# Key and value projections as plain fp32 matmuls in two halves of 64 tokens, and a weight ring of 14 slots

## The chip, the cores and the metric

The kernel runs on all 8 cores of one Trainium2 chip. Every core runs the same program on its own 64 of the 256 tokens and on one half of the output columns, so two cores share a group of tokens. Nothing passes between cores. The metric is the time of one execution in microseconds (us), as the slowest core gives it; lower is better. The profile is of one execution, and its rows are those of core 0, the slowest there, unless a row names another core. Die 0 holds cores 0 to 3 and die 1 cores 4 to 7.

## The reference

One decoder layer: a root-mean-square norm, one wide input projection, two attention mixers in parallel (NSA with compressed, selected and window keys; DSA with top-k keys), a gated merge, an output projection with residual, and a gated per-layer embedding. All tensors are float32. What the change touches is the part of the input projection that gives keys and values:

```python
def reference(...):
    h = _rms(x, norm_g[i])                      # 256 x 2048
    proj = h @ w_in[i]                          # 2048 x 11368
    (nq, nkc, nvc, nks, nvs, nkw, nvw, ng, nz,
     dq, dk, dv, iq, ik, iw, dz, mg_nsa, mg_dsa) = jnp.split(proj, split_points, axis=-1)
    ...
    y = jax.nn.sigmoid(mg_nsa) * (o_nsa @ w_up_nsa[i]) + jax.nn.sigmoid(mg_dsa) * (o_dsa @ w_up_dsa[i])
    x = x + y @ w_out[i]
    x = x + (p[i] @ w_ple_proj[i]) * jax.nn.sigmoid(_rms(x, ple_norm_g[i]) @ w_ple_gate[i])
```

Keys and values are needed for all 256 tokens on every core, the other columns only for the core's own 64. They come in four pairs of 512 columns: (nkc, nvc), (nks, nvs), (dk, dv) and (nkw, nvw).

## The kernel before, in words

**The stream of weights.** The weights come from HBM as 143 chunks, numbered in the order in which TensorE uses them. A chunk is 128 partitions by 2048 float32, 1 MB; only the first (`small`) and the last (`ga`, `gb`) are smaller. They lie in blocks: small, iq, nq, **kc**, nz, mg0, **ks**, c1, c2, dq, **dk**, dz, **kw**, mg1, mg2, mg3, then the up projections (un, ud), out0, out1, ple, ga and gb. SyncE issues the loads in this order (L293 to L300), most of them as pairs of 2 MB, into a ring of `RING` = 12 slots in SBUF. Before a load of `n` chunks from chunk `c` it waits until TensorE has used `c + n - 12` chunks (`chunk_used`), and all later loads stand behind this one in SyncE's queue.

**Blocks for the core's own tokens.** `own` (L887) multiplies `h_own`, 128 by 64 for each of 16 k tiles, as the stationary operand with 512 columns. It does so twice for each k tile: columns of the first group go to output partitions 0 to 63, those of the second to 64 to 127. That makes 4 matmuls for a chunk and 32 for a block of 8 chunks. Small work of other parts (transposes, index scores, attention) stands between the chunks of such blocks; attention stands between those of mg1 to mg3.

**The four key blocks.** `every` (L906 to L908) works on all 256 tokens as two tiles of 128 (`TT` = 2) and on 4 chunks of 4 k tiles. Each operand is split into a high and a low part of type fp32r. ScalarE rounds a chunk into `w_hi` (L427, two buffers) and VectorE subtracts into `w_lo` (L722, one slot beside each ring slot); the activations are split once (`hT_hi`, `hT_lo`). For each k tile and each tile of tokens three matmuls of 128 by 128 stationary and 512 columns follow: high by high, low by high and high by low. That makes 24 matmuls for a chunk and 96 for a block. TensorE waits for `w_split`, which VectorE raises; ScalarE waits for the chunk to land and for the buffer of `w_hi` that TensorE is to give back.

**What sets the order.** Everything is written out by hand: each engine runs its list in order and waits on semaphores. On ScalarE and VectorE the splits stand between the evacuations and norms of the blocks around them.

Of the kernel before, what the change touches and what calls it, by code (L numbers as in the profile page):

```python
# [20 lines left out]
F32, F32R = mybir.dt.float32, mybir.dt.float32r  # L21
ALU = mybir.AluOpType
# [3 lines left out]
P = 128  # L26
D = 2048
T = 256
TT = T // P
# [42 lines left out]
RING = 12  # L72
# [21 lines left out]
SPLIT = {name: KEY_CHUNKS * n for n, name in enumerate(KEY_BLOCKS)}  # L94
HI = 2
# [20 lines left out]
def build(nc, x_t, vec_d, p_t, w2_d, w_small, w_stream, w_gate, w_ple, out):  # L116
    ctx = ExitStack()

    def sb(name, shape, stack=None, dtype=F32):
        return (stack or ctx).enter_context(nc.sbuf_tensor(name, shape, dtype))  # L120

    def sem(name):
        return ctx.enter_context(nc.semaphore(name))

    with ctx:
        with ExitStack() as raw:
            ring = sb("ring", [P, RING, CHUNK], raw)

        w_lo = sb("w_lo", [P, RING, CHUNK], None, F32R)
# [58 lines left out]
        with ExitStack() as early:  # L188

            hT_lo = sb("hT_lo", [P, KD, T], early, F32R)  # L190
            h_own = sb("h_own", [P, KD, OWN], early)
# [6 lines left out]

        with ExitStack() as early:
            hT_hi = sb("hT_hi", [P, KD, T], early, F32R)  # L200
        prob = sb("prob", [P, 3, T])
        probT = sb("probT", [P, 3, TT, P])
        oT = sb("oT", [P, 2, HEADS, OWN])
        mg_t = [sb(f"mg_t{n}", [P, N]) for n in (1, 2, 3)]
# [14 lines left out]
        w_hi = sb("w_hi", [P, HI, CHUNK], None, F32R)  # L219
# [31 lines left out]
        h_hi, h_split, w_rounded, w_split = (sem(n) for n in ("h_hi", "h_split", "w_rounded", "w_split"))  # L251
# [144 lines left out]
        def _(act):  # L396
# [21 lines left out]
            def high_parts(name, chunks):  # L418

                for i in chunks:  # L420
                    c, n = START[name] + i, SPLIT[name] + i
                    slot, count = LANDING[c]
                    act.wait_ge(landed[slot], count)
                    if n >= HI:
                        before = KEY_BLOCKS[(n - HI) // KEY_CHUNKS]
                        act.wait_ge(chunk_used, START[before] + (n - HI) % KEY_CHUNKS + 1)
                    s.activation(w_hi[:, i % HI, :], ring[:, c % RING, :], ACT.Copy).then_inc(w_rounded, 1)  # L427

# [46 lines left out]
            for c in range(4):  # L475
                kts = slice(4 * c, 4 * c + 4)
                s.activation(hT_hi[:, kts, :], hT[:, kts, :], ACT.Copy).then_inc(h_hi, 1)
# [13 lines left out]
            high_parts("kc", (0, 1))  # L491
            block_out("nq", [(q_nat[0][:, :, :], 0, N, HG)])
            high_parts("kc", (2, 3))
# [12 lines left out]
            high_parts("ks", (0, 1))  # L506
# [3 lines left out]
            high_parts("ks", (2, 3))  # L510
# [14 lines left out]
            high_parts("dk", (0, 1))  # L525
            block_out("dq", [(q_nat[1][:, :, :], 0, N, HG)])
            high_parts("dk", (2, 3))
# [4 lines left out]
            high_parts("kw", (0, 1))  # L532
            gate_path(1, "dz")
            high_parts("kw", (2, 3))
# [48 lines left out]
        def _(dve):  # L583
# [75 lines left out]
            for c in range(4):  # L659
                kts = slice(4 * c, 4 * c + 4)  # L660
                dve.wait_ge(h_hi, c + 1)
# [55 lines left out]
            def low_parts(name, chunks):  # L717

                for i in chunks:
                    dve.wait_ge(w_rounded, SPLIT[name] + i + 1)  # L720
# [4 lines left out]
            low_parts("kc", (0, 1))  # L725
            q_normed(0, "nq")
            low_parts("kc", (2, 3))
# [17 lines left out]
            low_parts("ks", range(KEY_CHUNKS))  # L745
# [10 lines left out]
            low_parts("dk", (0, 1))  # L756
            q_normed(1, "dq")
            low_parts("dk", (2, 3))
            k_normed(DSA, "dk")
            low_parts("kw", (0, 1))  # L760
            z_gated(1, "dz")
            low_parts("kw", (2, 3))
# [96 lines left out]
        def _(pe):  # L859
# [35 lines left out]
            def every(name, hook=None):  # L895

                o = [acc_free(name, t) for t in range(TT)]
                pe.wait_ge(h_split, 4)
                for i in range(KEY_CHUNKS):
                    pe.wait_ge(w_split, SPLIT[name] + i + 1)  # L900
                    slot = (START[name] + i) % RING
# [353 lines left out]
```

## Time and profile before

| | |
|---|---|
| median of 3 runs | 446.84 us (446.79 to 447.51) |
| the profiled execution | 449.06 us |
| its span on core 0, first to last instruction | 447.2 us |
| spans of the 8 cores | 442.2 to 447.2 us |
| TensorE matmul busy | 400.7 us, 90% |
| TensorE weight loads busy | 205.7 us, 46% |
| VectorE, ScalarE busy | 111.2 us and 86.9 us |
| moved by DMA | 147.55 MB, mean 330 GB/s |

In the profile PE is TensorE's matmuls, PEld its weight loads, DVE VectorE, ACT ScalarE, POOL GpSimd and SP SyncE. PEclk is the clock granted to TensorE as a share of full speed, so 1.00 is 2.4 GHz and 0.50 is 1.2 GHz. DMA is the mean busy share of the 16 DMA engines. A float32 matmul of the program has two MATMUL records in the trace, one of fp32r has one. Records of neighbouring matmuls overlap, so their rate is read from the distance of their starts or from the busy time of a whole stretch, not from the mean of one record.

### The profile page before, as it was taken

To read this page: it belongs to the slowest core of one execution; us is meant where nothing else is said; L and a number is where in the kernel's file an instruction comes from. 1 tells how busy PE (TensorE), PEld (TensorE's weight loads), DVE (VectorE), ACT (ScalarE), POOL (GpSimd) and SP (SyncE) were. 2 spreads that over 40 slices of the span, in tenths; PEclk is the share of its full clock that TensorE was granted. 3 is DMA by queue.
4 is the path that set the end of the run, shared out by engine and by line. 5 is a ranking of instruction groups with operands and counts; after the bars stand their busy time and mean duration, and the time that the engine had idled before them with its cause. 6 is when DMAs were issued, how large, how long until landed. Compare 5 with 4: busy or idle time off the path is not lost.

```text
span 447.2 us, 4622 instructions; the slowest of 8 cores (442.2 to 447.2 us)
## 1 busy us (share of the span) xinstructions
PE 400.7 (90%) x1965; PEld 205.7 (46%) x1965; DVE 111.2 (25%) x231; ACT 86.9 (19%) x151; POOL 18.6 (4%) x49
## 2 busy tenths in 40 slices
PE   0699997999999999989999999999999979785865
PEld 0694332885335874247834883434443323222223
DVE  5905105563004311025214221222221101010101
ACT  5504014111122311132214212230321000000000
POOL 3001000100400001001010001000000000000010
PEclk9998887788888888877888888888999998899999
DMA  8999999999999999999999987999999999999995
GB/s 237 335 340 338 338 336 336 352 336 340 334 337 344 341 340 343 338 346 339 353 330 350 346 286 254 321 328 345 346 331 349 341 341 346 347 344 341 335 320 192
DMA packets 12869, 147.55 MB, mean 330 GB/s; under 512 B 1584, under 2 KB 1968, under 8 KB 4400
## 3 DMA queue, kind: packets, MB, share of 16 engines
q1 hardware_dynamic: 12336, 146.84, 96.8%
q10 hardware_dynamic: 512, 0.42, 0.4%
q8 instruction: 15, 0.25, 0.2%
q14 instruction: 6, 0.05, 0.0%
HBM read 146.99 MB, written 0.26 MB: 329 GB/s over the span
## 4 chain that ended last, share of the span: by engine, by line
PE 68%; DMA 27%; DVE 2%; ACT 1%; issue 1%; SPq 0%; DVEq 0%
PE acc L887 33%; DMA ring<-in_w_stream 11%; PE acc L906 8%; PE acc L907 8%; PE acc L908 8%; DMA ring<-in_w_ple 7%; DMA ring<-in_w_gate 5%; PE acc L942 3%; DMA ring<-in_w_small 3%; PE aux_s L1059 3%; PE aux_t L931 2%; PE acc L922 1%; DVE w_lo L722 1%; ACT w_hi L427 1%; PE acc L949 1%
## 5 line engine op out<-in xcount | busy, mean ns | idle before, releaser
L887 PE MATMUL acc<-ring,h_own 128*64 128x512 f32 x576 | 155.0, 691 | 0.7 <-DMA ring<-in_w_stream 0.7
L887 PEld LDWEIGHTS acc<-ring,h_own 128*64 128x64 f32 x576 | 43.1, 153 | 88.7 <-issue 85.3
L906 PE MATMUL acc<-w_hi,hT_hi 128*128 128x512 f32 x128 | 57.2, 447 | 5.1 <-DVE w_lo L722 5.1
L907 PE MATMUL acc<-w_hi,hT_lo 128*128 128x512 f32 x128 | 56.4, 441 | 0.0
L908 PE MATMUL acc<-w_lo,hT_hi 128*128 128x512 f32 x128 | 56.4, 441 | 0.0
L722 DVE TENSOR_TENSOR w_lo<-ring,w_hi 128x2048 fp32r<-128x2048 f32 x16 | 36.6, 2292 | 60.5 <-ACT w_hi L427 60.5
L887 PE MATMUL acc<-ring,yT 128*64 128x512 f32 x128 | 32.2, 647 | 10.8 <-DMA ring<-in_w_stream 10.8
L427 ACT ACTIVATE w_hi<-ring 128x2048 fp32r<-128x2048 f32 x16 | 30.5, 1913 | 58.1 <-PE acc L908 39.3
L906 PEld LDWEIGHTS acc<-w_hi,hT_hi 128*128 128x128 f32 x128 | 28.6, 223 | 14.9 <-issue 9.2
L887 PE MATMUL acc<-ring,oT 128*64 128x512 f32 x128 | 28.9, 605 | 3.2 <-DMA ring<-in_w_stream 3.2
L908 PEld LDWEIGHTS acc<-w_lo,hT_hi 128*128 128x128 f32 x128 | 28.5, 223 | 5.8
L907 PEld LDWEIGHTS acc<-w_hi,hT_lo 128*128 128x128 f32 x128 | 28.5, 223 | 5.6
L942 PE MATMUL acc<-ring,hT 128*128 128x64 f32 x64 | 13.9, 422 | 15.4 <-DMA ring<-in_w_small 15.4
L887 PEld LDWEIGHTS acc<-ring,yT 128*64 128x64 f32 x128 | 9.3, 148 | 31.2 <-issue 16.0
L887 PE MATMUL acc<-ring,x2T 128*64 128x384 f32 (+1 forms) x128 | 16.3, 388 | 7.3 <-DMA ring<-in_w_gate 7.2
L942 PEld LDWEIGHTS acc<-ring,hT 128*128 128x128 f32 x64 | 13.7, 332 | 15.4 <-DMA ring<-in_w_small 15.4
L887 PEld LDWEIGHTS acc<-ring,oT 128*64 128x64 f32 x128 | 8.9, 137 | 21.7 <-issue 16.7
L887 PEld LDWEIGHTS acc<-ring,x2T 128*64 128x64 f32 x128 | 7.5, 136 | 15.7 <-DMA ring<-in_w_gate 8.3
L818 DVE SCALAR_TENSOR_TENSOR mg_t<-mg_t,acc 128x512 f32<-128x512 f32 x4 | 2.8, 689 | 32.1 <-PE acc L887 32.1
L829 DVE TENSOR_SCALAR x<-acc 128x512 f32<-128x512 f32 x2 | 1.4, 692 | 35.6 <-PE acc L887 35.6
L703 DVE TENSOR_TENSOR junk<-k_nat 128x512 f32<-128x512 f32 x3 | 2.1, 693 | 30.9 <-ACT v_nat L415 30.9
L543 ACT ACTIVATE prob<-prob,neg_mx 128x256 f32<-128x256 f32 x12 | 6.0, 498 | 14.6 <-DVE neg_mx L777 14.6
(192 smaller groups left out, 247.7 us busy)
## 6 DMA issues: line engine op xcount, KB each, us to landing
ring<-in_w_stream SPq DMA_DIRECT2D x63, 2048.0 KB, 20.4
ring<-in_w_gate SPq DMA_DIRECT2D x8, 768.0 KB, 28.9
hT<-in_x_t SPq DMA_DIRECT2D x4, 512.0 KB, 7.7
ring<-in_w_stream SPq DMA_DIRECT2D x2, 1024.0 KB, 23.2
ring<-in_w_gate SPq DMA_DIRECT2D x3, 512.0 KB, 25.0
ring<-in_w_ple SPq DMA_DIRECT2D x1, 1024.0 KB, 32.4
ring<-in_w_small SPq DMA_DIRECT2D x1, 832.0 KB, 12.7
ring<-in_w_gate SPq DMA_DIRECT2D x2, 256.0 KB, 21.4
```

The costliest lines, as they stand in the source:

```text
L427: s.activation(w_hi[:, i % HI, :], ring[:, c % RING, :], ACT.Copy).then_inc(w_rounded, 1)
L543: s.activation(prob[:, br, :], prob[:, br, :], ACT.Exp, bias=neg_mx[:, br:br + 1], accum_out=rowsum[:, br + 1 if br < 2 else 3:br + 2 if b ...
L722: v.tensor_tensor(w_lo[:, slot, :], ring[:, slot, :], w_hi[:, i % HI, :].bitcast(F32), ALU.subtract).then_inc(w_split, 1)
L887: e = mm.matmul(o[half * OWN:(half + 1) * OWN, 0:width], src[:, kt, :], w[:, (2 * k + half) * width:(2 * k + half + 1) * width], start=(kt ...
L906: mm.matmul(o[t][:, :], high, w_hi[:, i % HI, cols], start=(kt == 0), stop=False)
L907: mm.matmul(o[t][:, :], low, w_hi[:, i % HI, cols], start=False, stop=False)
L908: e = mm.matmul(o[t][:, :], high, w_lo[:, slot, cols], start=False, stop=(kt == KD - 1))
L922: e = mm.matmul(o[tile * NBP:(tile + 1) * NBP, 0:HID], xf[:, kv, pos, :], w[:, k * HID:(k + 1) * HID], start=(pos < 4), stop=(pos >= CLEN ...
L931: e = mm.transpose(aux[b][0:w, at:at + rows], src, ident[0:rows, 0:rows])
L942: mm.matmul(o[:, t * ID:(t + 1) * ID], hT[:, kt, t * P:(t + 1) * P], w[:, kt * SMALL:kt * SMALL + ID], start=(kt == 0), stop=(kt == KD - 1))
L949: e = mm.matmul(o[half * OWN:(half + 1) * OWN, TT * ID:TT * ID + SMALL_OWN], h_own[:, kt, :], w[:, at:at + SMALL_OWN], start=(kt == 0), st ...
L1059: e = mm.matmul(aux[b][half * OWN:(half + 1) * OWN, out_cols], stationary[:, half * OWN:(half + 1) * OWN], moving[half], start=starts[0], ...
```

## The change

The split is gone: `w_hi`, `w_lo`, `hT_hi`, `hT_lo`, the functions `high_parts` and `low_parts` with their 16 calls each, and four semaphores. The key blocks multiply the ring's float32 chunks by float32 `hT` directly. Each tile of 128 tokens is taken as two halves of 64, the first half's result going to output partitions 0 to 63 and the second's to 64 to 127 of the same bank. That makes 4 matmuls for a k tile, 16 for a chunk and 64 for a block. TensorE now waits for the landing of a chunk itself. The ring has 14 slots. Some buffers moved in SBUF.

```diff
-RING = 12
+RING = 14
...
-        w_lo = sb("w_lo", [P, RING, CHUNK], None, F32R)
...
-            def high_parts(name, chunks):
...
-                    s.activation(w_hi[:, i % HI, :], ring[:, c % RING, :], ACT.Copy).then_inc(w_rounded, 1)
...
-            for c in range(4):
-                kts = slice(4 * c, 4 * c + 4)
-                s.activation(hT_hi[:, kts, :], hT[:, kts, :], ACT.Copy).then_inc(h_hi, 1)
...
-                v.tensor_tensor(hT_lo[:, kts, :], hT[:, kts, :], hT_hi[:, kts, :].bitcast(F32),
-                                ALU.subtract).then_inc(h_split, 1)
...
-                    v.tensor_tensor(w_lo[:, slot, :], ring[:, slot, :], w_hi[:, i % HI, :].bitcast(F32),
-                                    ALU.subtract).then_inc(w_split, 1)
...
             def every(name, hook=None):
 
                 o = [acc_free(name, t) for t in range(TT)]
-                pe.wait_ge(h_split, 4)
                 for i in range(KEY_CHUNKS):
-                    pe.wait_ge(w_split, SPLIT[name] + i + 1)
-                    slot = (START[name] + i) % RING
+                    w = chunk(START[name] + i)
                     for k in range(4):
-                        kt, cols = 4 * i + k, slice(k * N, (k + 1) * N)
+                        kt = 4 * i + k
                         for t in range(TT):
-                            high, low = (h[:, kt, t * P:(t + 1) * P] for h in (hT_hi, hT_lo))
-                            mm.matmul(o[t][:, :], high, w_hi[:, i % HI, cols], start=(kt == 0), stop=False)
-                            mm.matmul(o[t][:, :], low, w_hi[:, i % HI, cols], start=False, stop=False)
-                            e = mm.matmul(o[t][:, :], high, w_lo[:, slot, cols], start=False, stop=(kt == KD - 1))
+                            for half in range(2):
+                                at = t * P + half * OWN
+                                e = mm.matmul(o[t][half * OWN:(half + 1) * OWN, :], hT[:, kt, at:at + OWN],
+                                              w[:, k * N:(k + 1) * N], start=(kt == 0), stop=(kt == KD - 1))
                     e.then_inc(chunk_used, 1)
```

TensorE from the middle of nz through mg0 (the 52 matmuls on `h_own`) and the block ks to the compression `xf`, before:

```order
L931 MATMUL aux_o<-ident,kcv 128x128 x4
L887 MATMUL acc<-ring,h_own 64x512 x52
L906 MATMUL acc<-w_hi,hT_hi 128x512
L907 MATMUL acc<-w_hi,hT_lo 128x512
L908 MATMUL acc<-w_lo,hT_hi 128x512
```

The same place of the changed kernel, up to and with the compression:

```order
L874 MATMUL aux_o<-ident,kcv 128x128 x4
L832 MATMUL acc<-ring,h_own 64x512 x52
L850 MATMUL acc<-ring,hT 64x512 x64
L865 MATMUL acc<-ring,xf 32x256 x64
L832 MATMUL acc<-ring,h_own 64x512 x4
```

The three rows L906 to L908 stand 32 times in a row before, 96 matmuls; 64 matmuls of one kind take their place, with nothing before, between or behind them moved.

ScalarE from the gate of nz to the keys of ks, before (`mg_t` is the merge gate of mg0):

```order
L434 ACTIVATE z_gate<-acc,half_rstd_x 128x512
L427 ACTIVATE w_hi<-ring 128x2048 x2
L504 ACTIVATE mg_t<-acc,half_rstd_x 128x512
L427 ACTIVATE w_hi<-ring 128x2048 x2
L415 ACTIVATE k_nat<-acc,rstd 128x256
```

And of the changed kernel:

```order
L411 ACTIVATE z_gate<-acc,half_rstd_x 128x512
L476 ACTIVATE mg_t<-acc,half_rstd_x 128x512
L403 ACTIVATE k_nat<-acc,rstd 128x256
L403 ACTIVATE v_nat<-acc,rstd 128x256
L403 ACTIVATE k_nat<-acc,rstd 128x256
```

Only the roundings have left; the evacuations keep their order.

## Rows read from the trace of the kernel before

**Rows 1.** The page's slices, 11.2 us each: TensorE, its clock, DMA
```profile
PE   0699997999999999989999999999999979785865
PEclk9998887788888888877888888888999998899999
DMA  8999999999999999999999987999999999999995
GB/s 237 335 340 338 338 336 336 352 336 340 334 337 344 341 340 343 338 346 339 353 330 350 346 286 254 321 328 345 346 331 349 341 341 346 347 344 341 335 320 192
```
**Rows 2.** The chain that ended last, from 340 us: start, us, what
```profile
354.46 26.55 DMA ring<-in_w_stream
...
384.75 32.33 DMA ring<-in_w_ple
417.08 24.59 DMA ring<-in_w_gate
441.67 0.04 issue
```
**Rows 3.** TensorE's timeline at block borders: start, us, what, count, idle before
```profile
77.00 0.77 PE L906 MATMUL acc<-w_hi,hT_hi 128*128 128x512 f32 x1 [3.11 <-DVE w_lo L722]
103.95 0.70 PE L931 MATMUL aux_t<-ident,q_nat 128*128 128x128 f32 x4
187.82 2.33 PE L887 MATMUL acc<-ring,h_own 128*64 128x512 f32 x8 [0.69 <-DMA ring<-in_w_stream]
198.30 0.52 PE L906 MATMUL acc<-w_hi,hT_hi 128*128 128x512 f32 x1 [2.03 <-DVE w_lo L722]
225.94 10.73 PE L887 MATMUL acc<-ring,h_own 128*64 128x512 f32 x40
243.74 0.55 PE L906 MATMUL acc<-w_hi,hT_hi 128*128 128x512 f32 x1
269.17 6.53 PE L887 MATMUL acc<-ring,h_own 128*64 128x512 f32 x24
```
**Rows 4.** Line L887 alone, 13 chunks of nz and mg0: us, PE, PEld, clock, DMA
```profile
112.25:139.72 27.47, 27.47 (x104) 8.43 (x104) 0.81 1.00 336
```
**Rows 5.** Busy by stretch (us, PE PEld DVE ACT POOL, clock, DMA, GB/s)
```profile
77.00:80.00 3.00, 3.00 (x7) 2.42 (x8) 2.27 (x2) 1.28 (x2) 0.00 (x0) 0.50 1.04 355
139.72:165.14 25.42, 25.42 (x98) 20.89 (x97) 6.88 (x3) 4.70 (x4) 0.00 (x0) 0.81 1.00 339
198.30:203.00 4.70, 4.70 (x13) 3.74 (x14) 1.06 (x1) 2.49 (x2) 0.00 (x0) 0.59 0.97 342
256.00:277.00 21.00, 21.00 (x83) 13.32 (x83) 4.37 (x4) 4.01 (x6) 1.20 (x2) 0.81 0.80 268
269.17:337.10 67.93, 67.74 (x403) 28.64 (x404) 17.00 (x79) 16.46 (x57) 1.20 (x2) 0.87 0.96 322
314.00:354.00 40.00, 39.81 (x238) 15.83 (x236) 7.44 (x30) 7.35 (x26) 0.00 (x0) 1.00 1.00 342
```
**Rows 6.** SyncE's load issued at 271.5 us: issue, then time to its landing
```profile
L300 SPq DMA_DIRECT2D ring<-in_w_stream x1: 328/328/328, 271.5 to 271.5; - x1
...
DMA to landing us min/median/max: 10.0/10.0/10.0
```
**Rows 7.** Core 4's stretches, columns as in rows 5
```profile
165.00:200.00 35.00, 34.38 (x231) 14.69 (x230) 5.61 (x8) 6.91 (x14) 1.93 (x4) 0.81 1.00 341
200.00:226.00 26.00, 26.00 (x113) 18.99 (x114) 10.14 (x8) 8.55 (x10) 1.89 (x5) 0.96 1.00 346
226.00:270.00 44.00, 43.93 (x208) 25.54 (x204) 14.39 (x21) 12.78 (x17) 1.91 (x3) 1.00 1.00 343
```
**Rows 8.** Spans and granted clock of two cores
```profile
core 0: 447.2 us, clock 0.871
core 7: 442.5 us, clock 0.908
```

More of the change, by code:

```diff
@@ L19 @@
 from concourse import mybir
-F32, F32R = mybir.dt.float32, mybir.dt.float32r
+F32 = mybir.dt.float32
 ALU = mybir.AluOpType
@@ L93 @@
 KEY_CHUNKS = KD // 4
-SPLIT = {name: KEY_CHUNKS * n for n, name in enumerate(KEY_BLOCKS)}
-HI = 2
 ACCS = [name for name, _ in BLOCKS for _ in range(TT if name in KEY_BLOCKS else 1)]
@@ L125, in build @@
     with ctx:
-        with ExitStack() as raw:
-            ring = sb("ring", [P, RING, CHUNK], raw)
-        w_lo = sb("w_lo", [P, RING, CHUNK], None, F32R)
+        ring = sb("ring", [P, RING, CHUNK])
         x_own = sb("x_own", [P, KD, OWN])
@@ L187, in build @@
             hT = sb("hT", [P, KD, T], early)
-        with ExitStack() as early:
-            hT_lo = sb("hT_lo", [P, KD, T], early, F32R)
             h_own = sb("h_own", [P, KD, OWN], early)
@@ L197, in build @@
         g_t = sb("g_t", [P, N])
[L199 to L204, printed above, removed]
         with ExitStack() as early:
@@ L218, in build @@
             work = sb("work", [P, T], early)
-        w_hi = sb("w_hi", [P, HI, CHUNK], None, F32R)
+        prob = sb("prob", [P, 3, T])
+        probT = sb("probT", [P, 3, TT, P])
+        oT = sb("oT", [P, 2, HEADS, OWN])
+        mg_t = [sb(f"mg_t{n}", [P, N]) for n in (1, 2, 3)]
         junk = sb("junk", [P, N])
@@ L250, in build @@
         drained = [sem(f"drained_{n}") for n in ("t", "s0", "s1", "o")]
-        h_hi, h_split, w_rounded, w_split = (sem(n) for n in ("h_hi", "h_split", "w_rounded", "w_split"))
         cleared, consts, gates_const, halves = (sem(n) for n in ("cleared", "consts", "gates_const", "halves"))
@@ L416, in block_out @@
                 e.then_inc(acc_out[b], 1)
-            def high_parts(name, chunks):
[L420 to L426, printed above, removed]
-                    s.activation(w_hi[:, i % HI, :], ring[:, c % RING, :], ACT.Copy).then_inc(w_rounded, 1)
             def gate_path(m, name):
@@ L489, in _ @@
                     s.activation(rel[:, e, :], aux[b][:, :], ACT.Relu).then_inc(drained[b], 1)
-            high_parts("kc", (0, 1))
             block_out("nq", [(q_nat[0][:, :, :], 0, N, HG)])
-            high_parts("kc", (2, 3))
             turned(BT, T_NQ, qT[0][:, :, :], aux[BT][:, :].rearrange("p (j n) -> p j n", j=HG))
@@ L504, in merge_gate @@
                 s.activation(mg_t[n][:, :], acc[b][:, :], ACT.Tanh, scale=half_rstd_x[:, 0:1]).then_inc(acc_out[b], 1)
-            high_parts("ks", (0, 1))
             act.wait_ge(dsa_step, 2)
             merge_gate(0)
-            high_parts("ks", (2, 3))
             keys_out(SLC, "ks")
@@ L524, in _ @@
                          scale=0.5).then_inc(drained[BO], 1)
-            high_parts("dk", (0, 1))
             block_out("dq", [(q_nat[1][:, :, :], 0, N, HG)])
-            high_parts("dk", (2, 3))
             turned(BO, O_KCN, kcT[:, :], aux[BO][:, 0:NBP], scale=k_gain[:, 0:1])
@@ L531, in _ @@
             keys_turned(DSA, T_DK)
-            high_parts("kw", (0, 1))
             gate_path(1, "dz")
-            high_parts("kw", (2, 3))
             keys_out(WIN, "kw")
@@ L656, in _ @@
             v.tensor_scalar(gates[:, :, 0], gates[:, :, 0], row_mask[:, :], None, ALU.mult).then_inc(gates_step, 1)
-            for c in range(4):
-                kts = slice(4 * c, 4 * c + 4)
-                dve.wait_ge(h_hi, c + 1)
-                v.tensor_tensor(hT_lo[:, kts, :], hT[:, kts, :], hT_hi[:, kts, :].bitcast(F32),
-                                ALU.subtract).then_inc(h_split, 1)
             for r in range(2):
@@ L715, in z_gated @@
                                        op0=ALU.add, op1=ALU.mult).then_inc(z_ready, 1)
-            def low_parts(name, chunks):
-                for i in chunks:
-                    dve.wait_ge(w_rounded, SPLIT[name] + i + 1)
-                    slot = (START[name] + i) % RING
-                    v.tensor_tensor(w_lo[:, slot, :], ring[:, slot, :], w_hi[:, i % HI, :].bitcast(F32),
-                                    ALU.subtract).then_inc(w_split, 1)
-            low_parts("kc", (0, 1))
             q_normed(0, "nq")
-            low_parts("kc", (2, 3))
             dve.wait_ge(filled[BO], O_FOLD)
@@ L744, in _ @@
             z_gated(0, "nz")
-            low_parts("ks", range(KEY_CHUNKS))
             k_normed(SLC, "ks")
@@ L755, in _ @@
             v.tensor_scalar(kc_nat[:, :], kc_nat[:, :], rc[:, :], None, ALU.mult).then_inc(kc_ready, 1)
-            low_parts("dk", (0, 1))
             q_normed(1, "dq")
-            low_parts("dk", (2, 3))
             k_normed(DSA, "dk")
-            low_parts("kw", (0, 1))
             z_gated(1, "dz")
-            low_parts("kw", (2, 3))
             k_normed(WIN, "kw")
```

1 line of the change is left out of this document (removed).

## The prediction

> **What bounds the kernel now.** I read the slices first [rows 1]: both TensorE and the DMA engines look full. The DMA share is 9 almost everywhere at 335 to 350 GB/s, with one dent at slices 24 and 25, about 257 to 279 us. TensorE is full from 22 us to about 350 us, at a clock of 0.8 until about 313 us, and has gaps after that. So there are two phases, and the question is which resource sets the end of each.
>
> The chain that ended last says it for the second [rows 2]: from 354.5 us to 441.67 us it is almost only transfers. After 354 us a late transfer moves the end one for one, and TensorE does not matter.
>
> The dent says it for the first. From 256 to 277 us the DMA engines are busy 0.80 of the time while TensorE is busy all of it [rows 5]: the ring is full, and transfers wait for TensorE to give slots back. TensorE reaches the end of kw at 269.17 us [rows 3]. The load issued at 271.5 us, 10.0 us from issue to landing [rows 6], is the one that waited for 74 used chunks, kw's last and one of mg1 (73 chunks stand before mg1), so it is the load of chunks 84 and 85 (84 + 2 - 12 = 74). It landed at 281.5 us. Behind it come 43 MB up to out1, 1 MB of ple and 8 MB of gates, 52 MB, landed by 441.67 us: 3.08 us for 1 MB. From the last landing to the span's end are 5.5 us.
>
> So before, TensorE cost the stream only a few microseconds at one place. Other cores, like core 7 with 442.5 us, lost nearly none [rows 8]. That is the floor that the stream alone sets.
>
> **Part 1: the matmuls.** The new form is the one of `own`: two halves of 64 beside each other, float32, 512 columns. The stretch with 13 chunks of it and nothing else takes 27.47 us for 104 records [rows 4], which are 52 matmuls, so 0.528 us each. A key block has 64: 33.8 us. Before, ks took 25.42 us for its 96 matmuls at the same clock of 0.81 [rows 5]. Each block is 8.4 us longer, four blocks 33.6 us. Against the form of the row three things differ: the two halves load different stationary columns, they read the same weight columns, and the result alternates between two banks. None adds columns to stream, and weight loads take 8.43 us of the 27.47 us in the row, so I take 0.528 us. Bounds: above, if the halves did not overlap at all, 1.056 us each and 33.8 us more for a block; below, the same work at full clock, 0.81 x 0.528 = 0.43 us and 27.5 us for a block.
>
> The Trainium skill (FP8 and Floating Point Precision, TensorE Precision Notes) says that true FP32 takes 4 passes through the array. Against three fp32r matmuls this rule speaks against the change, a ratio of 1.33, and the rows agree: 33.8 over 25.42 is 1.33. By the rule alone a block would cost a third more, 8.5 us, and the sum would be the same to half a microsecond.
>
> **Part 2: what goes on TensorE's path.** TensorE waited 3.11 us before kc and 2.03 us before dk for `w_lo`, and 0.69 us in dq for a transfer [rows 3]. All three go: the chunks of kc have long landed, and in dq TensorE will be some 12 us later than the stream is now. That is 5.8 us. After the two waits the granted clock was 0.50 from 77 to 80 us and 0.59 from 198.3 to 203 us [rows 5]; at 0.81 this work is 3.0 x (1 - 0.50/0.81) = 1.1 us and 4.7 x (1 - 0.59/0.81) = 1.3 us shorter. Together 2.4 us.
>
> **Part 3: ScalarE and VectorE.** They lose 16 roundings, 16 subtractions and the split of the activations. In the stretch of ks they are busy 4.70 and 6.88 us of 25.42 us [rows 5], so they bound nothing, and their relief is already counted as the waits of part 2. I give it nothing more; at worst, what TensorE waits on from them (norms, attention) comes no later than now, since they start no later relative to TensorE.
>
> **Part 4: the ring.** A load now waits for 14 chunks back. At the end of kw the stream is two chunks further, 2 x 3.08 = 6.2 us. It is worth this only if the ring is full there, which part 5 shows. In the first 200 us the stream never paused [rows 1], so it gives nothing there.
>
> **Part 5: the sum.** The end of kw moves by 33.6 - 5.8 - 2.4 = +25.4 us, from 269.17 to 294.6 us. The load that needs 74 used chunks is now that of chunks 86 and 87 (86 + 2 - 14 = 74). It is issued one chunk after kw, at 294.6 + 2.2 = 296.8 us, and lands 10.0 us later, at 306.8 us. The stream without a pause would have had these chunks at 281.5 us plus 6.2 us, less what the dent took, so the ring is full and TensorE decides. Behind it are 50 MB at 3.08 us: 154.0 us, so the last landing is at 460.8 us instead of 441.7 us. TensorE must keep up meanwhile: mg1 to mg3, 24 chunks with attention, took 67.93 us at a mean clock of 0.87 [rows 5], which at 0.81 is 72.7 us, 3.03 us for a chunk. That is just under 3.08 us, so nothing or about 1 us is lost.
>
> The shift is +19.1 us. The profiled execution took 449.06 us, so its like would be 468 us; against the median of 446.84 us, 2.2 us lower, it is 466 us. I forecast **466 us**, 4.3% slower. With what mg may lose and the difference between profile and median, this case's own range is 463 to 470 us.
>
> **Rival 1: the clock comes back before kw.** Core 4 ran at 0.81 until about 200 us, at 0.96 in the next stretch and at 1.00 through kw [rows 7]. If this happens on every core of the changed kernel, dk begins at about 208.1 us (before: 198.30 less the wait of 2.03, plus 8.4 - 1.1 - 3.1 for kc, 8.4 for ks and -0.7), and at full clock dk, dz and kw take 28.3, 14.5 and 27.5 us: end of kw 278.4 us, load issued at 280.2 us, landed at 290.2 us, all landed at 444.2 us. The shift is 2.5 us and the time 449 us. For it: six of eight cores may do so, core 0 did not. Against it: core 4's return follows the place where TensorE ran out of weights in dq, and in the new kernel TensorE has a backlog there and no gap; and the slowest core counts. The Trainium skill (TensorE: Matmul & The Clock Gate, Part 1) says that a die with three cores in dense matmuls is held at a lower clock while the load lasts. By it the denser kernel keeps 0.81 through kw, and the time is that of my forecast; the 0.81 of rows 4 agrees. Chance 20%, with times between 449 and 463 us when only part of the stretch is freed.
>
> **Rival 2: not slower, as the full clock holds from kc on.** The decisive quantity is when kw ends: if by 275.5 us, the load of chunks 86 and 87 lands by 287.7 us and all weights by 441.7 us, as now. That asks for blocks of 29.1 us in place of 33.8 us, 0.454 us for a matmul; at full clock it is 0.43 us. Then only the stream counts, and the time is that of core 7, some 4 us below now: 443 us. It could be so if float32 passes in half arrays draw less than fp32r passes in the full one. Against it: exactly this form ran 27 us long at 0.81 [rows 4]. Chance 6%, mostly below 446 us.
>
> **Rival 3: the two halves overlap less than in `own`.** Each further 10% on a key matmul is 3.4 us for a block and 13.5 us for the end: 480 us and more. It would come from two different stationary loads in a row. Against it: the loads are hidden three times over in rows 4. Chance 4%.
>
> **Rival 4: the ring's two slots don't help,** because the loads behind a full ring are paced by TensorE through mg anyway. Then the 6.2 us of part 4 are missing: 472 us. For it: TensorE's 3.03 us for a chunk is near the stream's 3.08 us. Against it: near is not above. Chance 4%.
>
> **How the numbers follow.** My case has 66%, rival 1 20%, rivals 2, 3 and 4 have 6, 4 and 4%. The range of 450 to 472 us holds my case, nearly all of rival 1 and half of rival 4. A change of about 0.2% is what a measurement of this kernel can tell. Faster by more than that: 4%. Within it: 3%, from the edges of rivals 1 and 2. Slower: 93%.
>
> **What the profile after would show.** Right: a key block takes 33.8 us at 0.81; no wait for VectorE before kc and dk, and no clock of 0.5 behind it; kw ends near 295 us; the DMA share has a deep dent before and around it, some 20 us of lost stream in all; and from mg on the loads run at 3.08 us for 1 MB to a last landing near 461 us. Wrong: a clock above 0.81 in dk or kw (rival 1 or 2), a block much off 33.8 us at 0.81 (rival 3), or a stream that still stalls all through mg (rival 4). I would be wrong in the whole if the end of kw moved and the last landing did not.

## The result: 0.5% slower, and where the forecast of 4.3% went

The changed kernel took 449.29 us (448.40 to 449.91, 4 runs) where the kernel before took 446.81 us. The ratio is 1.0049 with a 95% interval of 1.003 to 1.0069. The direction was forecast, the size was not: +2.5 us instead of +19.

The page of the changed kernel, TensorE's and the DMA engines' slices of core 3, the slowest (11.2 us for each digit, columns as in [rows 1]):

```profile
PE   0599999999989998999999999999999996777865
PEclk9999899999889897998998989999999899898999
DMA  7999999999999999999999998999999999999994
GB/s 208 345 335 339 338 338 337 338 341 338 345 337 330 345 343 341 343 335 342 348 328 348 341 344 293 309 324 340 348 332 338 335 350 340 344 339 340 333 321 172
```

TensorE is nearly full from 22 to about 360 us, as forecast. But PEclk is a mix of 9s and 8s where [rows 1] has 8s up to 313 us. The dent in the stream stands at slices 25 to 27, one later than before, and is shallower (lowest slice 293 GB/s against 254).

The key blocks kc, ks, dk and kw on the same core, and the first spells of the clock (us, busy time of PE PEld DVE ACT POOL, granted clock, DMA share, GB/s):

```profile
71.17:99.52 28.35, 28.35 (x132) 9.26 (x129) 11.04 (x32) 0.69 (x1) 1.43 (x3) 1.00 1.00 340
133.11:163.45 30.34, 30.34 (x131) 9.60 (x127) 0.00 (x0) 0.69 (x1) 0.00 (x0) 0.91 1.00 340
195.47:226.72 31.25, 31.25 (x136) 10.11 (x134) 2.07 (x3) 1.57 (x3) 1.40 (x3) 0.91 1.00 342
243.59:274.13 30.54, 30.54 (x131) 9.92 (x128) 0.69 (x1) 1.26 (x2) 0.00 (x0) 0.90 1.00 341
...
44.00:59.00 15.00, 15.00 (x60) 4.66 (x57) 0.00 (x0) 0.69 (x1) 0.00 (x0) 0.81 1.00 333
60.00:114.00 54.00, 53.54 (x274) 18.46 (x272) 14.29 (x38) 6.03 (x11) 6.83 (x11) 1.00 1.00 340
114.00:129.00 15.00, 15.00 (x60) 4.67 (x58) 0.69 (x1) 1.26 (x2) 0.00 (x0) 0.81 1.01 346
```

The four blocks took 120.5 us where the forecast had four times 33.8 us, 135.2 us: on this core the clock was taken to 0.81 for 15 us at a time and given back (such a stretch at 0.81 is called a spell below). So kw ended at 274.1 us, not 294.6 us. No row of the blocks waits for VectorE any more, and no clock of 0.5 follows a wait there. ScalarE and VectorE fell from 87 and 111 us busy to 53.5 and 70.3 us; nothing in the time can be put down to it.

The blocks are not all of it. Between ks and dk TensorE ran out of weights three times, which the forecast had ruled out, and behind the first of these waits the clock was 0.55 for 4 us (the timeline, then the stretch in the columns of [rows 5]):

```profile
175.56 3.10 PE L832 MATMUL acc<-ring,h_own 128*64 128x512 f32 x8 [1.61 <-DMA ring<-in_w_stream]
187.52 1.94 PE L832 MATMUL acc<-ring,h_own 128*64 128x512 f32 x8 [0.79 <-DMA ring<-in_w_stream]
193.70 1.94 PE L832 MATMUL acc<-ring,h_own 128*64 128x512 f32 x8 [0.95 <-DMA ring<-in_w_stream]
...
176.00:180.00 4.00, 4.00 (x10) 0.59 (x6) 0.00 (x0) 0.00 (x0) 0.00 (x0) 0.55 0.97 344
```

At the higher clock TensorE had caught up with the stream, so it had no backlog left when dk began at 195.5 us. By the forecast's sum dk would have begun at 209.2 us (294.6 us less two blocks of 33.8 us and the 17.8 us of dz in [rows 3]). So 13.7 of the 20.5 us that kw came earlier were there before dk, and 6.8 us came in dk, dz and kw.

The load of chunks 86 and 87 on core 3 (issue, then time to its landing), the answer to [rows 6]:

```profile
L288 SPq DMA_DIRECT2D ring<-in_w_stream x1: 328/328/328, 276.1 to 276.1; - x1
...
DMA to landing us min/median/max: 10.3/10.3/10.3
```

and the end of the chain of waits (start, us, what), the answer to [rows 2]:

```profile
379.41 36.25 DMA ring<-in_w_ple
415.66 26.55 DMA ring<-in_w_gate
442.21 0.04 issue
```

Issued 2.0 us after kw, landed at 286.4 us, and then 50 MB until 442.2 us: 3.12 us for 1 MB. These are the steps of the prediction with another end of kw, and they explain why the 19 us did not come. They do not explain the 2.5 us that did: at 3.08 us for 1 MB the last weights would have landed at 440.4 us, 1.3 us before those of the profile before (441.7 us), and they landed 0.5 us after them. Where these 1.8 us went is open; the eight cores of this one execution have spans from 442.9 to 447.7 us.

In later runs the changed kernel also took 466 to 468 us, in executions in which some cores stayed longer at the lower clock that the forecast had assumed, and the medians in the table below are over all executions, while its ratios are meant to compare undisturbed ones.

### The profile page after: what moved, and what is told of

Read it like the earlier page. It is cut to its first block, busy times and chain, and to the rows that moved or that the text cites. A ratio compares the mean times of both kernels' runs of the same rounds, so it can differ in the third digit from the quotient of the medians.

```text
span 447.7 us, 4821 instructions; the slowest of 8 cores (442.9 to 447.7 us)
## 1 busy us (share of the span) xinstructions
PE 400.8 (90%) x2093; PEld 154.5 (35%) x2093; DVE 70.3 (16%) x211; ACT 53.5 (12%) x131; POOL 18.7 (4%) x49
## 4 chain that ended last, share of the span: by engine, by line
PE 49%; DMA 41%; issue 4%; DVE 2%; ACT 2%; SPq 1%; POOL 0%; DVEq 0%; ACTq 0%
PE acc L850 27%; DMA ring<-in_w_stream 24%; PE acc L832 15%; DMA ring<-in_w_ple 8%; DMA ring<-in_w_gate 6%; PE acc L885 3%; DMA ring<-in_w_small 3%; PE aux_s L1002 2%; ACT prob L509 1%; PE acc L892 1%; PE aux_t L900 1%; PE aux_t L874 1%; PE acc L865 1%; DVE prob L712 1%; PE aux_o L874 1%
## 5 line engine op out<-in xcount | busy, mean ns | idle before, releaser
L832 PE MATMUL acc<-ring,h_own 128*64 128x512 f32 x576 | 140.9, 636 | 5.1 <-DMA ring<-in_w_stream 5.1
L850 PE MATMUL acc<-ring,hT 128*64 128x512 f32 x512 | 119.8, 630 | 0.0
L832 PEld LDWEIGHTS acc<-ring,h_own 128*64 128x64 f32 x576 | 40.6, 143 | 84.9 <-issue 76.0
L850 PEld LDWEIGHTS acc<-ring,hT 128*64 128x64 f32 x512 | 38.3, 144 | 78.6 <-issue 78.6
L832 PE MATMUL acc<-ring,oT 128*64 128x512 f32 x128 | 30.7, 639 | 1.0 <-DMA ring<-in_w_stream 1.0
L885 PEld LDWEIGHTS acc<-ring,hT 128*128 128x128 f32 x64 | 13.7, 332 | 16.4 <-DMA ring<-in_w_small 16.4
L403 ACT ACTIVATE k_nat<-acc,rstd 128x256 f32<-128x256 f32 x6 | 2.8, 474 | 65.3 <-PE acc L850 65.3
L865 PE MATMUL acc<-ring,xf 128*32 128x256 f32 x128 | 7.6, 397 | 0.0
L579 DVE TENSOR_REDUCE sq_sum<-sq 128x256 f32<-128x1024 f32 x4 | 7.5, 1910 | 0.0
L438 ACT ACTIVATE hT<-hT,vec 128x256 f32<-128x256 f32 x16 | 6.8, 496 | 1.5 <-DVE x_own L570 1.4
L360 POOL TENSOR_TENSOR xf<-kvT,vec 128x240 f32<-128x240 f32 x8 | 5.4, 725 | 31.6 <-ACT kvT L393 31.6
```

The lines of the kernel that those rows point to most:

```text
L360: g.tensor_tensor(xf[:, kv, l0:l0 + CSTR, grp * NC:(grp + 1) * NC], view[:, :, half:half + NC], vec[:, at:at + CSTR].unsqueeze(2).to_broad ...
L438: s.activation(hT[:, kt, :], hT[:, kt, :], ACT.Copy, scale=vec[:, V_NORM + kt:V_NORM + kt + 1]).then_inc(h_ready, 1)
L579: v.tensor_reduce(sq_sum[:, c, :], sq[:, c % 2, :].rearrange("p (k t) -> p t k", k=4), AXX, ALU.add).then_inc(sq_summed, 1)
L832: e = mm.matmul(o[half * OWN:(half + 1) * OWN, 0:width], src[:, kt, :], w[:, (2 * k + half) * width:(2 * k + half + 1) * width], start=(kt ...
L850: e = mm.matmul(o[t][half * OWN:(half + 1) * OWN, :], hT[:, kt, at:at + OWN], w[:, k * N:(k + 1) * N], start=(kt == 0), stop=(kt == KD - 1))
L865: e = mm.matmul(o[tile * NBP:(tile + 1) * NBP, 0:HID], xf[:, kv, pos, :], w[:, k * HID:(k + 1) * HID], start=(pos < 4), stop=(pos >= CLEN ...
```

## The experiments

The kernels came in four sets, each on one chip and with the kernel before beside it. Between sets only ratios are compared, as the kernel before itself took 457.2, 447.2, 449.5 and 447.3 us in them (why set a is 10 us slower was not found); times of cores are compared only between sets b and d, where it agrees.

| | | us, median | ratio to before, 95% |
|---|---|---|---|
| set a | kernel before again | 457.32 | 1.0004 (0.997 to 1.0039) |
| | full 128, ring 14 | 457.80 | 1.001 (0.9975 to 1.0045) |
| | split kept, ring 12 | 469.45 | 1.0263 (1.0183 to 1.0344) |
| | ring 12 | 465.51 | 1.0205 (1.0118 to 1.0291) |
| set b | changed kernel | 451.07 | 1.0083 (1.0066 to 1.01) |
| | ring 12 | 458.50 | 1.0318 (1.027 to 1.0366) |
| | half of the key work | 446.79 | 0.9993 (0.9978 to 1.0008) |
| | kernel before, activations zero | 447.65 | 1.0011 (0.9997 to 1.0025) |
| set c | changed kernel | 455.13 | 1.0128 (1.0102 to 1.0155) |
| | full 128, ring 14 | 452.24 | 1.0053 (1.0033 to 1.0073) |
| | float32 in kc and ks only | 449.52 | 1.0008 (0.9995 to 1.002) |
| | float32 in dk and kw only | 451.64 | 1.0049 (1.0023 to 1.0075) |
| set d | changed kernel | 466.70 | 1.0086 (1.0055 to 1.0117) |
| | a quarter more key work | 479.20 | 1.0704 (1.0662 to 1.0745) |
| | activations rounded | 451.03 | 1.0087 (1.0056 to 1.0118) |
| | full 128, ring 14 | 452.03 | 1.01 (1.0064 to 1.0135) |

**Is the hold of the clock the kernel's?** The kernel before, unchanged:

> The kernel before, run again, to see whether its long hold of the clock at 0.81 (from about 40 us to 205 us on six cores, to 313 us on two) belongs to the kernel or to that one execution. Theory F (the form of the key matmuls sets how long the clock is held down): mean granted clock again 0.86 to 0.92 on every core, key blocks ks at 25.4 us and a clock of 0.81 in them. Theory H (the hold was a state of the chip at that hour, whatever the kernel): clock as in the changed kernel, 0.92 to 0.95, key blocks near 22 us. Time in both: 446 to 448 us.

Its cores on that chip:

```profile
core 0: 448.4 us, clock 0.973
...
core 4: 454.6 us, clock 0.902
```

Its 80 core spans of set a have mean clocks from 0.82 to 0.98, from one execution to the next. So neither theory holds as stated: the same kernel is held long, shortly or hardly at all, and [rows 1] showed one case of it. The time was missed too, 457.3 us for 446 to 448 us.

**The floor of the stream.** Nearly half of the key work (14 of 32 pairs of k tile and tile of tokens) left out:

```diff
-                        for t in range(TT):
+                        for t in range(TT if kt in (0, KD - 1) else 1):
```

> The changed kernel without 14 of the 16 k tiles of the second tile of tokens in each key block, so the keys and values of the last 128 tokens are not computed; about half of the key matmuls are gone and the stream of weights is the same. Theory C: this is the floor that the stream sets, 442 to 444 us of span where the kernel before has 445 (3 to 5 us below the kernel before), and no dent in the DMA share. If something other than TensorE holds the stream back at kw, the dent stays.

0.9993: the same time as before. The profiled cores' spans are 441.7 to 444.6 us, the floor that was named, and the dent is gone (DMA share 0.99 from 256 to 284 us), but the slowest of eight at the floor is not much below the 445 us of the kernel before. So Theory C had the floor right and my 3 to 5 us of room was not there: the kernel before had already nothing to gain from TensorE, except on a core like core 0 of its profile.

**The rest of the sum, tested.** The changed kernel again:

> The changed kernel again, on the chip on which the kernel before and the others are timed too. The sum of the prediction with the clock that was granted, not the one assumed (Theory C, clock): a core whose mean clock is above 0.95 ends as early as a core of the kernel before (about 451 us of span where the kernel before has 451), a core near 0.88 ends 8 to 15 us later, and the ratio to before is 1.00 to 1.02. Rival Theory P (price: the key matmuls themselves cost less than 0.528 us at 0.81): spans do not depend on the clock and the ratio is 1.005 at any clock.

Core 0 had one spell at 0.81 from 44 to 204 us and full clock behind it, core 2 no such long spell. The two stretches of core 0's clock, then its ks and kw, then core 2's ks:

```profile
44.00:204.00 160.00, 160.00 (x736) 52.88 (x734) 18.00 (x45) 14.26 (x28) 8.71 (x15) 0.81 0.99 334
206.00:300.00 94.00, 93.63 (x480) 33.43 (x478) 11.00 (x31) 11.34 (x29) 3.81 (x7) 1.00 0.98 334
...
143.03:176.82 33.79, 33.79 (x134) 10.42 (x134) 0.00 (x0) 0.69 (x1) 0.00 (x0) 0.81 0.98 336
249.32:276.96 27.64, 27.64 (x132) 9.34 (x130) 0.69 (x1) 1.27 (x2) 0.00 (x0) 1.00 1.00 341
...
134.18:161.96 27.78, 27.78 (x134) 9.22 (x134) 0.00 (x0) 0.69 (x1) 0.00 (x0) 0.99 1.00 343
```

and how these cores ended:

```profile
core 0: 446.8 us, clock 0.924
core 1: 448.9 us, clock 0.924
core 2: 443.8 us, clock 0.985
core 3: 443.1 us, clock 0.985
```

The price of 33.8 us at 0.81 is right to 0.01 us and that of 27.5 us at full clock to 0.3 us; Theory P falls. The spell that ends at 204 us is rival 1 of the prediction: it gave kw's end as 278.4 us and 449 us, and core 0 measured 277.0 us, the set 451.07 us (a shift of 3.9 us where rival 1 had 2.5 us). TensorE is full on both sides of 204 us, so the clock did not come back because TensorE ran out of weights.

With the clock that the forecast had assumed, the changed kernel was seen in set d:

> The changed kernel beside the three others of this call, as their measure: 0.5 to 1.3% slower than before, mean granted clock 0.90 to 0.95.

Cores 6 and 7 of its profile had a second spell, right behind the first. Core 6: the spells, ks and kw, and the load of chunks 86 and 87; then two cores of the same execution:

```profile
44.00:204.00 160.00, 160.00 (x736) 53.07 (x734) 17.73 (x43) 13.96 (x28) 8.03 (x13) 0.81 0.98 330
212.00:372.00 160.00, 160.00 (x739) 57.73 (x737) 19.71 (x83) 22.07 (x69) 2.40 (x4) 0.81 0.89 305
...
144.21:178.00 33.79, 33.79 (x134) 10.49 (x134) 0.00 (x0) 0.69 (x1) 0.00 (x0) 0.81 0.98 340
258.65:292.44 33.79, 33.79 (x132) 10.68 (x130) 0.69 (x1) 1.26 (x2) 0.00 (x0) 0.81 0.68 246
...
L288 SPq DMA_DIRECT2D ring<-in_w_stream x1: 328/328/328, 294.6 to 294.6; - x1
...
DMA to landing us min/median/max: 10.6/10.6/10.6
...
core 5: 447.3 us, clock 0.925
core 6: 464.2 us, clock 0.867
```

kw ends at 292.3 us (forecast 294.6), the load is issued at 294.6 us (296.8) and lands at 305.2 us (306.8), all weights have landed at 458.7 us (460.8). Six of nine executions had such a pair of cores (one had two) and took 466.0 to 468.4 us, the other three 451.2 to 451.4 us. A second spell was on core 0 of the kernel before too, clock 0.8 up to 313 us in [rows 1]; that execution was 2.2 us above the median. In set d four cores of the kernel before had mean clocks of 0.82 to 0.83 in one of twelve executions, which took 449.55 us against a median of 447.32 us. So a hold that costs the kernel before about 2 us costs the changed one 15 to 17 us: the change makes the kernel sensitive to it. Whether it also makes the second spell more frequent is not shown. The expectation for the ratio held (1.0086), that for the clock held on all cores but those with the second spell.

**Does TensorE's time go one for one into the end?** A quarter more key matmuls:

```diff
-                    for k in range(4):
+                    for k in (0, 1, 2, 2, 3):
```

> The changed kernel with one of every four k tiles of a key block multiplied twice (20 matmuls for a chunk instead of 16), so a key block takes at a mixed clock about what the forecast gave it at 0.81: 34 us at full clock, up to 42 us at 0.81. Theory C (the forecast's sum is right and only its clock was not): kw ends 25 to 35 us later than in the kernel before, the dent in the DMA share is 15 us deep or more, and the time is 465 to 480 us. Rival: much of the added time is hidden beside the stream and the time stays below 460 us.

479.2 us, 7.0% slower, with kw's end at 305.0 us on its slowest core. Its ks and kw:

```profile
151.84:194.03 42.19, 42.19 (x166) 12.98 (x166) 0.00 (x0) 0.69 (x1) 0.00 (x0) 0.81 0.78 264
270.53:305.03 34.50, 34.50 (x164) 11.64 (x162) 0.69 (x1) 1.27 (x2) 0.00 (x0) 1.00 0.83 274
```

The slowest core of the changed kernel in set b, core 4, reached kw's end at 277.4 us. Against it kw ends 27.5 us later here (by the start of the next matmul, 304.9 us), and the span is 27.7 us longer (477.2 against 449.5 us). Below that point TensorE's time is nearly free. With half of the key work gone core 0 reaches kw's end at 249.7 us and its last weights land at 439.0 us; core 2 of the changed kernel in set b has 264.8 and 438.2 us, core 0 there 277.0 and 441.2 us, core 6 of set d 292.3 and 458.7 us, and core 1 here 305.0 and 471.8 us. Past the point where the ring is full, TensorE's time is paid in full, and Theory C holds. The dent is in two places, ks (DMA share 0.78) and kw (0.83); from 100 to 330 us the share is 0.88, which makes some 28 us of lost stream, an estimate.

**The ring.** The change without its two slots, `RING = 12`, in two sets:

> The changed kernel with a ring of 12 slots. If the ring is full at the end of kw and two slots are worth two chunks of the stream: 6 us slower than the changed kernel, 455 us. If its stall is smaller than that: 1 to 4 us slower. If the ring does not matter (rival 4 of the prediction): 449 us.

> The changed kernel with a ring of 12, beside the one with 14. Where the ring is full at the end of kw two slots are worth 6 us: cores with a clock below 0.93 end 6 us later than those of the kernel with 14 slots, cores above 0.97 end alike, and the median is 4 to 8 us slower than with 14. If the ring does not matter: the same as with 14.

In set b 12 slots cost 7.4 us more than 14 by the medians (458.50 against 451.07 us), where 6.2 us had been worked out and 4 to 8 us expected. The executions with 12 slots spread from 456.5 to 476.4 us, so cores with the same clock say it better: core 0 (clock 0.920; 0.924 with 14 slots) reaches kw's end 1.0 us later and its last weights land 8.7 us later (449.9 against 441.2 us), while core 4, at a clock of 0.987, ends at 443.7 us, like the cores at 0.985 with 14 slots. Rival 4 falls. In set a the kernel with 12 slots took 457.7 to 470.9 us, above all three expected times, and without the changed kernel beside it that decides nothing. Core 0's stream in set b between 165 and 190 us, behind ks, with 12 slots and then with 14:

```profile
165.00:190.00 25.00, 25.00 (x194) 9.64 (x192) 2.07 (x3) 2.86 (x7) 1.22 (x2) 0.81 0.80 266
```

```profile
165.00:190.00 25.00, 25.00 (x194) 9.53 (x190) 2.07 (x3) 3.02 (x7) 1.22 (x2) 0.81 0.93 321
```

Where the clock stays at 0.81 up to 204 us, the ring is first full behind ks, not only at kw as part 4 of the prediction said. Two slots bring the stream's share there from 0.80 to 0.93. On core 3 of the result, with its higher clock, there was no such stall (share 1.00 from 165 to 195 us).

**Halves or the full array?** The two halves as one matmul:

```diff
-                            for half in range(2):
-                                at = t * P + half * OWN
-                                e = mm.matmul(o[t][half * OWN:(half + 1) * OWN, :], hT[:, kt, at:at + OWN],
-                                              w[:, k * N:(k + 1) * N], start=(kt == 0), stop=(kt == KD - 1))
+                            e = mm.matmul(o[t][:, :], hT[:, kt, t * P:(t + 1) * P],
+                                          w[:, k * N:(k + 1) * N], start=(kt == 0), stop=(kt == KD - 1))
```

> The changed kernel with each tile of 128 tokens as one float32 matmul on the full array instead of two halves of 64. The columns to stream are the same. Theory F1 (the half-array form lets the clock recover): the clock falls back to a long hold at 0.81, key blocks take 33.8 us and the time is 460 to 466 us. Theory F2 (float32 passes, not the halves, let it recover): clock 0.92 to 0.95 and 449 us, as in the changed kernel. If full-array float32 matmuls don't take the time of two halves side by side, the block shows it directly.

> The changed kernel with full-array float32 matmuls of 128 tokens instead of two halves of 64. Theory W (a pair of halves costs what one full matmul costs, 1.056 us at 0.81, so the halves give nothing): within 0.3% of the changed kernel on the same chip, key block ks 33.8 us at 0.81. Rival: the clock or the hidden weight loads make one form better by more than 0.3%.

> The changed kernel with one full-array matmul of 128 tokens instead of two halves. At the same clock a block takes the same time (27.7 us at full clock). Theory G (one full matmul draws less than two halves, so the clock is down less): mean clock higher by 0.01 and the time 0.3 to 0.8% below the changed kernel, as on the chip before. Rival: alike within 0.2%.

Its block ks at full clock, core 0 of set a:

```profile
136.58:164.31 27.73, 27.73 (x70) 12.14 (x72) 0.00 (x0) 0.69 (x1) 0.00 (x0) 1.00 1.00 336
```

27.73 us, against 27.78 us in halves (core 2 of set b, clock 0.99): the halves give nothing, and Theory W is right on the price. The time is another matter. In set c the full form was 0.7% faster with intervals apart, its block ks at a clock of 0.88 on core 7 (31.28 us) where the halves had 0.81 (33.79 us). In set d, where nearly every core had one spell until about 205 us, it was the same (1.01 against 1.0086), and Theory G falls there. So there may be an effect of the form on how often the clock goes down when spells are short; one set shows it, and why is open. In set a its mean clock over all cores and executions was 0.949, as Theory F2 has it and not F1, but the kernel before had 0.923 there and both theories missed the time (457.8 us), so without the changed kernel beside it they are not decided.

**Values.** Two kernels with other values in the key blocks, the kernel before with zeros and the changed one with rounded activations:

```diff
-                s.activation(hT_hi[:, kts, :], hT[:, kts, :], ACT.Copy).then_inc(h_hi, 1)
+                s.activation(hT_hi[:, kts, :], hT[:, kts, :], ACT.Copy, scale=0.0).then_inc(h_hi, 1)
...
-                v.tensor_tensor(hT_lo[:, kts, :], hT[:, kts, :], hT_hi[:, kts, :].bitcast(F32),
+                v.tensor_tensor(hT_lo[:, kts, :], hT_hi[:, kts, :].bitcast(F32), hT_hi[:, kts, :].bitcast(F32),
                                 ALU.subtract).then_inc(h_split, 1)
```

```diff
-                    s.activation(hT[:, kt, :], hT[:, kt, :], ACT.Copy, scale=vec[:, V_NORM + kt:V_NORM + kt + 1]).then_inc(h_ready, 1)
+                    s.activation(hT[:, kt, :].bitcast(mybir.dt.float32r), hT[:, kt, :], ACT.Copy, scale=vec[:, V_NORM + kt:V_NORM + kt + 1]).then_inc(h_ready, 1)
```

> The kernel before with the activations of the key blocks set to zero (hT_hi and hT_lo), so keys and values are zero; every instruction, wait and transfer is the same. Theory D (the clock is held down by what flows through TensorE in the key blocks): mean clock up from 0.92 to 0.95 or more and the time at the floor of the stream, 3 to 4 us below before. Theory S (the hold depends only on how full TensorE is): clock and time as before.

> The changed kernel with the normalised activations rounded to fp32r as ScalarE writes them, so the low part of the stationary operand is zero; all instructions are the same, the results lack the low part. Theory D (on a chip with short holds, what flows through TensorE decides how often the clock is taken down): in the key blocks the clock is above that of the changed kernel by 0.03 or more, and the time 0.3% or more below it. Theory S (values don't matter): both alike. On a chip with one hold until about 205 us both theories give the same clock.

Zeros: mean clock 0.916 over all its cores and runs, against 0.912 of the kernel before, and 1.0011; Theory D as stated (0.95 or more) falls for this set. Rounded: 1.0087 against 1.0086. Both met the one long spell, from about 44 to about 200 us, whatever the values were. Two things leave a smaller effect open. With zeros a pair of cores had a clock of 0.97 to 0.98 in two of ten executions, the kernel before in none of 23. And the second spell, on some cores in six of nine executions of the changed kernel, came in none of the six with rounded values and none of the four in the full-array form. With short spells values stay untested.

**The split's own price.** Float32 matmuls, but ScalarE and VectorE still split and TensorE waits:

> Float32 matmuls in halves as in the changed kernel, but ring of 12 and ScalarE and VectorE still round and subtract every chunk and TensorE still waits for them; the results of the split are not used. Theory F (only TensorE's form sets the clock): clock 0.92 to 0.95; the waits before kc and dk return (3 and 2 us), and with two slots less the time is 452 to 458 us. Theory E (the work of ScalarE and VectorE holds the clock down): clock 0.86 to 0.89 and 460 to 472 us.

1.0263, against 1.0205 for the same ring without it. The intervals overlap, so the waits' 5.8 us are neither confirmed nor refuted. The mean clock was 0.942 with the split and 0.943 without it, so Theory E (the work of ScalarE and VectorE holds the clock down) falls, though the time of 469 us lay in its range; it was above what Theory F expected, like that of its partner with 12 slots.

**Which half of the change costs?** The split form kept in two blocks and the float32 form in the others; below, the kernel with float32 in kc and ks (the other keeps the split in kc and ks instead):

```diff
+SPLIT_BLOCKS = ('dk', 'kw')
...
+                            if name not in SPLIT:
+                                for half in range(2):
+                                    at = t * P + half * OWN
+                                    e = mm.matmul(o[t][half * OWN:(half + 1) * OWN, :], hT_hi[:, kt, at:at + OWN].bitcast(F32),
+                                                  w[:, k * N:(k + 1) * N], start=(kt == 0), stop=(kt == KD - 1))
+                                continue
```

> The changed kernel beside the three others of this call, as their measure. Where the clock is held at 0.81 from about 42 us to about 205 us and then given back, the ratio to before is again 1.006 to 1.010.

> Half of the change: kc and ks as float32 matmuls in halves, dk and kw with the three fp32r passes and the split, ring of 12. (The float32 blocks take the rounded activations as stationary operand, so their low part is left out.) With the clock held until about 205 us, kc and ks cost 8.4 us more each, less the wait before kc, and fill the ring at the end of ks: Theory A (what a longer block costs depends on whether the ring is full behind it, and it is full first at ks): 4 to 9 us slower than before. Theory B (only the end of kw counts, and dq gives time back before it): 0 to 2 us slower.

> The other half: dk and kw as float32 matmuls in halves, kc and ks with three passes and the split, ring of 12 (low part of the activations left out in the float32 blocks). At full clock after 205 us a float32 block takes 27.7 us where three passes take 20.6 us. Theory A: the ring is full at most for a moment at kw: 0 to 3 us slower than before, less than the early half. Theory B: all of the slowdown of the ring-12 version is here: 6 to 11 us slower.

0.1% and 0.5%, where the whole change costs 1.3% with two slots more. My Theory A said 4 to 9 us for the early half and fell; Theory B said 6 to 11 us for the late half and fell too. The likely reading, argued and not shown, is that a half of the cost fits beside the stream, in the time that TensorE would have waited in dq or behind mg, and both together do not. Against it: both halves also had the higher clock (means of 0.939 and 0.925 over their cores and runs, the changed kernel 0.911), so the comparison is not one of TensorE's work alone. The changed kernel's 1.0128 in this set was above the 1.006 to 1.010 expected: its spells here were short but many, and that expectation had assumed one long one.

## Why the prediction was wrong

- **Part 1, the price of a key block: right.** 33.79 us at 0.81, forecast 33.8 us; the rival of halves that overlap less (rival 3) is refuted by the same row.
- **Part 2, the waits: two of three gone.** Those for VectorE are gone, but their price was not measured by itself, since the kernel that kept them was inconclusive. The wait in dq for a transfer, which was to go because TensorE would be 12 us behind the stream, grew on core 3 of the result from 0.69 to 3.35 us in three pieces. It is absent on core 0 of set b, where the clock was 0.81 up to 204 us as the forecast had it.
- **Part 3: not contradicted.** No run shows a gain from the relief of ScalarE and VectorE.
- **Part 4, the ring: right in size, 7.4 us for 6.2 us,** but at a clock of 0.81 the ring is full behind ks already, which the text denied for the first 200 us.
- **Part 5, "33.6 - 5.8 - 2.4 = +25.4 us": the step that failed.** It took the clock of 0.81 from kc through kw, as core 0 had it in [rows 1], for what the slowest core would have, and so priced all four blocks at 33.8 us. In the result they took 28.4, 30.3, 31.3 and 30.5 us, the blocks between them were shorter too, and kw ended 5.0 us later than on core 0 of [rows 3], not 25.4 us. The steps behind it (issue, 10 us to landing, 3.08 us for 1 MB) hold within 2 us wherever they were checked: 286.4 us and 442.2 us in the result, 305.2 us and 458.7 us on core 6 of set d.
- **Rival 1 has the time of the result, not its course.** It said 449 us, and 449.29 us were measured, but on core 3 the clock did not stay at 0.81 until 200 us and then return: it went up and down all the time, and dk began at 195.5 us where rival 1 had 208.1 us. That the numbers meet is partly luck. Rival 1's course came in sets b and d. The argument against it, that the clock returned before because TensorE ran out of weights in dq, is refuted: it returns at 204 us with TensorE full. Why the clock of one execution differs from that of the next is open. The Trainium skill's rule for a die under dense load (TensorE: Matmul & The Clock Gate, Part 1), read as "the denser kernel keeps 0.81 through kw", did not carry either: 0.81 is right as a level, but in set b the load went on at full clock.
- **What the rows had to say.** Of the eight cores before, six were like core 4 in [rows 7] up to the end of kw. The profiled execution was 2.2 us above the median, and the slowest core in it was one with the second spell. The base was the exception, and its second spell was read as a trait of the kernel. The mean clock of a core would not have told this. Core 2 of the profile before had the lowest mean of all, but full clock from 206 to 297 us, through most of dk and all of kw, and its span is 2.7 us below that of core 0:

```profile
core 2: 444.5 us, clock 0.861
...
206.00:297.00 91.00, 90.59 (x481) 51.42 (x479) 28.30 (x63) 24.27 (x50) 3.18 (x6) 1.00 1.00 344
```

- **Rival 2 met its condition and still failed.** kw's end at 274.1 us is before its 275.5 us, and the load landed at 286.4 us, before its 287.7 us, yet the time was not 443 us. That floor holds on single cores only: with half of the key work gone the time was 446.79 us, 0.9993 of the kernel before's own.

## What to carry to other kernels

Read the granted clock of every core, stretch by stretch, before taking that of the slowest into a sum, and ask whether the profiled execution is above the median because of it; work the sum out at both clocks and give each its chance by how many cores show it. When transfers set the end, TensorE's time is free until the ring is full and is paid one for one past that point, so a change that spends this reserve may measure 0.9% slower in one execution and 4% in another of the same set (451.2 and 466.7 us against 447.3 us). Splitting one full matmul of 128 stationary columns into two halves beside each other bought nothing here (27.78 us for a block against 27.73 us).

## What was not expected of the hardware

- The lower clock comes in spells of two kinds. One is short and comes many times: 15 us on core 3 of the result, 6 to 9 us on core 4 of the same execution, about 15 us in much of set c, where one also lasted from about 117 to 183 us (core 7). The other is one spell of about 160 us (44 to 204 us), in sets b and d, in some executions followed by a second (212 to 372 us). Sets c and d ran on the same chip, so this is not a matter of which chip it is. What decides between the two kinds was not found.
- The two cores of a pair (0 and 1, 2 and 3, and so on) have nearly the same mean clock: 0.924 and 0.924, 0.985 and 0.985 in one execution of set b, 0.867 and 0.866 in one of set d, on one die with cores that have others. Over the 113 executions of this case's kernels the two of a pair differ by 0.004 in the mean, neighbours of different pairs on one die by 0.017.
- The long spell also came with zeros as the stationary values of the key blocks (mean clock 0.916 against 0.912).
